# Three places for scaled projections, two gates finished at their units, a later place for one pair of sample rows, and other banks in the branch stage of a two-layer hybrid decoder

**Profiler page.** How to read it: one execution, slowest core, us unless ns; L and a number is a source line. 1 busy time by engine, 2 the same in 40 slices (tenths; PEclk the granted TensorE clock), 3 DMA queues, 4 the chain that set the end, 5 groups by cost and what they waited for, 6 DMA issues and landing times.

```text
span 1498.7 us, 30982 instructions
## 1 busy us (share of the span) xinstructions
PE 1466.2 (98%) x11388; PEld 1416.8 (95%) x11388; DVE 800.7 (53%) x1282; ACT 668.8 (45%) x1109; POOL 348.4 (23%) x349
## 2 busy tenths in 40 slices
PE   8999999989999999999999999999899999999997
PEld 8999999988878999999999999999797799999997
DVE  6555446745455755554455454475454467555443
ACT  6444344444553544434444444444445445444442
POOL 1322112211214332221122221131121153222200
PEclk9999999999999999999999999999999999999999
DMA  8985565977774778546788846769687547984563
GB/s 330 333 301 179 167 201 167 347 259 256 254 241 125 265 286 303 196 136 202 221 308 304 280 140 184 211 230 335 196 273 263 192 134 286 330 282 154 150 206 110
DMA packets 94979, 349.80 MB, mean 233 GB/s; under 512 B 12336, under 2 KB 23856, under 8 KB 92208
## 3 DMA queue, kind: packets, MB, share of 16 engines
q1 hardware_dynamic: 94752, 348.64, 69.4%
q10 hardware_dynamic: 144, 0.03, 0.0%
HBM read 343.51 MB, written 94.37 MB: 292 GB/s over the span
## 4 chain that ended last, share of the span: by engine, by line
PE 93%; POOL 2%; DVE 2%; issue 1%; ACT 1%; DVEq 0%; POOLq 0%; ACTq 0%
PE ps L625 28%; PE ps L626 28%; PE ps L627 28%; PE ps L870 2%; PE ps L884 2%; POOL ma L1552 1%; PE ps L721 1%; PE ps L806 1%; DVE e L1382 1%; PE ps L770 1%; PE ps L984 0%; POOL mlo L1555 0%; PE ps L731 0%; PE ps L795 0%; ACT e L1121 0%
## 5 line engine op out<-in xcount | busy, mean ns | idle before, releaser
L1219 DVE TENSOR_TENSOR wlo<-raw,whi 128x1024 fp32r<-128x1024 f32 (+2 forms) x414 | 483.7, 1169 | 381.8 <-ACT whi L1003 381.5
L625 PE MATMUL ps<-xhi,whi 128*128 128x320 f32 x2048 | 644.5, 315 | 3.0 <-DVE wlo L1219 2.6
L627 PE MATMUL ps<-xhi,wlo 128*128 128x320 f32 x2048 | 634.5, 310 | 0.0
L626 PE MATMUL ps<-xlo,whi 128*128 128x320 f32 x2048 | 634.5, 310 | 0.0
L1003 ACT ACTIVATE whi<-raw 128x1024 fp32r<-128x1024 f32 (+2 forms) x414 | 397.8, 963 | 307.4 <-PE ps L627 306.5
L625 PEld LDWEIGHTS ps<-xhi,whi 128*128 128x128 f32 x2048 | 386.1, 189 | 20.1 <-issue 19.0
L626 PEld LDWEIGHTS ps<-xlo,whi 128*128 128x128 f32 x2048 | 386.3, 189 | 0.4
L627 PEld LDWEIGHTS ps<-xhi,wlo 128*128 128x128 f32 x2048 | 386.1, 189 | 0.0
L625 PE MATMUL ps<-act_hi,whi 128*128 128x320 f32 x704 | 217.5, 309 | 0.0
L626 PE MATMUL ps<-act_lo,whi 128*128 128x320 f32 x704 | 217.5, 309 | 0.0
L627 PE MATMUL ps<-act_hi,wlo 128*128 128x320 f32 x704 | 217.5, 309 | 0.0
(11 more groups left out here) (149 smaller groups left out, 1204.8 us busy)
## 6 DMA issues: line engine op xcount, KB each, us to landing
out_new_a_sample<-in_cache_a SPq DMA_DIRECT2D x128, 510.0 KB, 5.5
raw<-in_ffn_gate SPq DMA_DIRECT2D x87, 512.0 KB, 3.7
raw<-in_ffn_up SPq DMA_DIRECT2D x87, 512.0 KB, 4.8
raw<-in_w_in SPq DMA_DIRECT2D x80, 512.0 KB, 4.5
kvc<-in_kcache SPq DMA_DIRECT2D x52, 512.0 KB, 6.2
kvc<-in_vcache SPq DMA_DIRECT2D x52, 512.0 KB, 4.7
raw<-in_ffn_down SPq DMA_DIRECT2D x64, 384.0 KB, 3.2
raw<-in_ffn_down SPq DMA_DIRECT2D x64, 320.0 KB, 3.0
```

The source lines that it names most:

```text
L625: pe.matmul(out, w0, hi, start=first, stop=False)
L626: pe.matmul(out, w0, lo, start=False, stop=False)
L627: return pe.matmul(out, w1, hi, start=False, stop=last)
L1219: nc.vector.tensor_tensor(wlo[:, (base + s) % RING, 0:tiles * P], raw[:, (base + s) % RAW, 0:tiles * P], whi[:, (base + s) % RING, 0:tiles ...
```

**Timings so far.**

| what | value |
|---|---|
| measured, median of 3 | 1500.5 us (1500.01 to 1501.58) |
| the profiled execution's own time | 1500.46 us |
| span of its trace | 1498.7 us |
| PE busy | 1466.2 us, 98% |
| DVE, ACT, POOL busy | 53%, 45%, 23% |
| chain of work that ended last | PE 93%, POOL 2%, DVE 2%, issue 1%, ACT 1% |
| mean DMA rate | 233 GB/s |
| one rounding of a full unit to `whi` (L1003), mean | 963 ns |
| one copy of a projection to `zs` (L1087), mean | 436 ns |

**Reference program.**

```python
D_MODEL, SEQ, DEPTH, DEC_BATCH, DEC_SEQ, PAST_LEN = 1024, 256, 2, 8, 8, 2048
def reference(...):
    for l in range(DEPTH):
        ...
        xp = xp + 0.5 * _swiglu(_rms(xp, norm_ffn1[l]), *f1)
        xs = xs + 0.5 * _swiglu(_rms(xs, norm_ffn1[l]), *f1)
        yp, bp = _mixer_prompt(_rms(xp, norm_mix[l]), *mw)
        ys, bs = _mixer_sample(_rms(xs, norm_mix[l]), (cache_a1[l], cache_a2[l], cache_a3[l]), cache_b[l], *mw)
        xp = xp + yp
        xs = xs + ys
        xp = xp + 0.5 * _swiglu(_rms(xp, norm_ffn2[l]), *f2)
        xs = xs + 0.5 * _swiglu(_rms(xs, norm_ffn2[l]), *f2)
        ...

def _swiglu(h, wg, wu, wd):
    return (jax.nn.silu(h @ wg) * (h @ wu)) @ wd
...
def _mixer_output(oa_list, la_list, ob, lb, ga, gb, sinks, w_ba, w_bb, w_out):
    ...
    merged = jax.nn.sigmoid(ga) * (oa @ w_ba) + jax.nn.sigmoid(gb) * (ob @ w_bb)
    return merged @ w_out
```

**Modification.**

- `t1` has three places instead of two, so POOL, when it scales projection n, waits for the user of n-3 and not of n-2.
- The sample rows' output steps X and W are not put behind a unit that has an O step, so those of the second half move from unit 38 to unit 39, the last.
- The branch stage's first unit goes to banks 3 and 4 and the second to 0 and 1. The wait for the last projection's copy moves from the first to the second branch unit; the first waits for the last scores' use instead.
- Gates 14 and 15 are finished (DVE) at their units and not inside the branch stage.
- At the start, DVE does one addition of 4x320 squares and not three additions, and PE sums the four remaining rows with four float32 products where it had one. ACT and DVE round the fifth weight unit ahead of the root and the reciprocal. The load of the constants is issued behind the loads of the first SwiGLU and not ahead of them.

```diff
--- before.py
+++ after.py
@@ -91,6 +91,7 @@
 SINKED = [i for i, _i in enumerate(ITEMS) if _i[0] in ("B", "SB")]
 KV_RING = 5
 KST = 3
+T1 = 3
 QK_GATES, QK_GATE0 = 12, 5
 ROWS_LATER = 3
 
@@ -133,7 +134,7 @@
                 if word[0] == "S" and part == parts(i) - 1:
                     norm.append(("N", i))
         for n in range(2):
-            if ("Y", SA0 + n) in steps and ("W", SA0 + n) not in steps:
+            if ("Y", SA0 + n) in steps and ("W", SA0 + n) not in steps and "O" not in BEATS.get(u, ""):
                 steps += [("X", SA0 + n), ("W", SA0 + n)]
                 low.append(("L", SA0 + n))
         steps += low
@@ -232,7 +233,7 @@
 BK_O = 7
 BK_DN = 4
 BK_WO = 5
-BK_BR = ((0, 1), (3, 4))
+BK_BR = ((3, 4), (0, 1))
 
 
 def build(nc, a):
@@ -291,7 +292,7 @@
 
             sts = sb("sts", [P, N_SA], F32, att)
             osb = sb("osb", [P, 2 * P], F32, att)
-            t1 = sb("t1", [P, 2, TOK], F32, att)
+            t1 = sb("t1", [P, T1, TOK], F32, att)
             cosr = sb("cosr", [P, TOK], F32, att)
             sinr = sb("sinr", [P, TOK], F32, att)
             mx = sb("mx", [P, 4], F32, att)
@@ -600,10 +601,11 @@
                     w = (a["ffn1_gate"], a["ffn1_up"])[n % 2]
                     cols = {"a": slice(0, HALF_UNIT), "b": slice(HALF_UNIT, UT * P), "w": slice(0, UT * P)}[part]
                     sp.dma_start(raw[:, n, cols], w[n // 2, :, cols]).then_inc(half_in[n] if part == "a" else raw_in[n], 16)
-            sp.dma_start(const[:, :], a["const"]).then_inc(const_in, 16)
-            sp.dma_start(sinks[:, :, :], a["sinks"]).then_inc(const_in, 16)
             for L in range(DEPTH):
                 ffn_loads(L, 0)
+                if L == 0:
+                    sp.dma_start(const[:, :], a["const"]).then_inc(const_in, 16)
+                    sp.dma_start(sinks[:, :, :], a["sinks"]).then_inc(const_in, 16)
                 mixer_loads(L)
                 ffn_loads(L, 1)
             for n in range(XPARTS):
@@ -694,7 +696,10 @@
                 if L == 0 and f == 0:
                     start_units()
                     gate_up(0, (2,))
-                    sum_squares(0)
+                    pe.wait_ge(tree_done, 1)
+                    for k in range(KD // 2):
+                        mm = pe.matmul(ps[:, BK_O, 0:TOK], ones[:, :], sq0[:, k, :], start=k == 0, stop=k == KD // 2 - 1)
+                    mm.then_inc(ms_ready, 1)
                     gate_up(0, (3,))
                 else:
                     first_units(L, U_GU[f], L * 3 + 2 * f, first_gate_up)
@@ -901,7 +906,7 @@
                         src = qk[:, qk_slot(*COLS[u]), :]
                         pe.wait_ge(rope_done, L * 17 + QK_UNITS.index(u) + 1)
                     else:
-                        src = t1[:, u % 2, :]
+                        src = t1[:, u % T1, :]
                         pe.wait_ge(t1_done, L * N_IN + u + 1)
                     if n >= 1:
                         pe.wait_ge(kvtok_done, L * 14 + n)
@@ -946,8 +951,10 @@
                     pe.wait_ge(wlo_done, L * NU + U_BR + m + RAW + 1)
                     if m == 0:
                         pe.wait_ge(s_olo, L * NI + NI)
-                        pe.wait_ge(zs_done, L * N_IN + N_IN)
+                        pe.wait_ge(s_masked, L * NI + NI)
                     else:
+                        if m == 1:
+                            pe.wait_ge(zs_done, L * N_IN + N_IN)
                         pe.wait_ge(taken, L * NR + R_BR + m + RING - 1)
                     for k in range(BR_TILES):
                         out = ps[:, ba if k < 2 else bb, 0:TOK]
@@ -1034,6 +1041,9 @@
 
             def ffn_act(L, f):
                 def gate_up(i, first, tiles):
+                    early = first and L == 0 and f == 0
+                    if early:
+                        round_unit(L, U_GU[f] + 4, i, 4, 0, tiles[0])
                     if first:
                         root(L * 3 + 2 * f)
                     for s in range(4):
@@ -1041,7 +1051,8 @@
                             act.wait_ge(taken, L * NR + i * 4 + R_GU[f] + s + RING + 1)
                             nc.scalar.activation(gate_s[:, s // 2, :], gate_s[:, s // 2, :], ACT.Silu)\
                                 .then_inc(silu_done, 1)
-                        round_unit(L, U_GU[f] + 4, i, 4, s, tiles[s])
+                        if not (early and s == 0):
+                            round_unit(L, U_GU[f] + 4, i, 4, s, tiles[s])
                         if s % 2 == 1:
                             act.wait_ge(prod_done, L * 2 * KF + i * 2 + f * KF + s // 2 + 1)
                             j = i * 2 + s // 2
@@ -1112,7 +1123,7 @@
                         if k == 0:
 
                             act.wait_ge(kvc_used, L * N_KV + 2 * CT)
-                        nc.scalar.activation(gate(k), t1[:, n % 2, :], ACT.Tanh, scale=0.5).then_inc(gtanh_done, 1)
+                        nc.scalar.activation(gate(k), t1[:, n % T1, :], ACT.Tanh, scale=0.5).then_inc(gtanh_done, 1)
                     elif kind == "S" and n[1] == parts(n[0]) - 1:
                         i = n[0]
                         segs = segments(i)[1]
@@ -1246,6 +1257,9 @@
 
             def ffn_vec(L, f):
                 def gate_up(i, first, tiles):
+                    early = first and L == 0 and f == 0
+                    if early:
+                        rest_unit(L, U_GU[f] + 4, i, 4, 0, tiles[0])
                     if first:
                         invert(L * 3 + 2 * f)
                     for s in range(4):
@@ -1255,7 +1269,8 @@
                             dve.wait_ge(actlo_done, L * 2 * KF + i * 2 + f * KF + s // 2 + 1)
                         nc.vector.tensor_tensor((gate_s, up_s)[s % 2][:, s // 2, :], ps[:, s, 0:TOK], rinv[:, :],
                                                 ALU.mult).then_inc(taken, 1)
-                        rest_unit(L, U_GU[f] + 4, i, 4, s, tiles[s])
+                        if not (early and s == 0):
+                            rest_unit(L, U_GU[f] + 4, i, 4, s, tiles[s])
 
                 def down(i, tail):
                     norm = L * 3 + 1 + 2 * f
@@ -1309,7 +1324,7 @@
                             nc.vector.tensor_tensor(sh[:, :], sh[:, :], sinr[:, :], ALU.mult).then_inc(shs_done, 1)
                             dve.wait_ge(shs_done, L * 17 + k + 1)
                             dve.wait_ge(t1_done, L * N_IN + n + 1)
-                            nc.vector.tensor_tensor(qk[:, qk_slot(*COLS[n]), :], t1[:, b, :], sh[:, :], ALU.add)\
+                            nc.vector.tensor_tensor(qk[:, qk_slot(*COLS[n]), :], t1[:, n % T1, :], sh[:, :], ALU.add)\
                                 .then_inc(rope_done, 1)
                             if COLS[n] == ("q", 3, 3):
                                 dve.wait_ge(rope_done, L * 17 + k + 1)
@@ -1345,8 +1360,7 @@
                                     strided(to, 5 * step_j + f0, ((step_b, 4), (step_j + 1, NT))), src)
                         mm.then_inc(qm_done, 1)
                     elif kind == "G":
-                        if G_UNITS.index(n) < 14:
-                            finish_gate(G_UNITS.index(n))
+                        finish_gate(G_UNITS.index(n))
                     elif kind == "S":
                         i, part = n
                         what, c, t = ITEMS[i]
@@ -1435,9 +1449,6 @@
                     nc.vector.tensor_tensor(mb[:, m % 2, :], ps[:, bb, 0:TOK], gate(2 * m + 1), ALU.mult)\
                         .then_inc(taken, 1)
                     rest_unit(L, U_BR + 4, 0, 0, m, BR_TILES if m < 4 else UT)
-                    if m in (2, 4):
-
-                        finish_gate(13 + m // 2)
                 for m in range(KD):
                     dve.wait_ge(unit_used, L * NU + U_WO + m + RING + 1)
                     add_to_x(L, BK_WO + m % 2, m, R_WO + m, 1.0)
@@ -1466,10 +1477,7 @@
             rest_unit(0, 0, 0, 0, 2, UT)
             dve.wait_ge(sq_done, KD)
             nc.vector.tensor_tensor(sq0[:, 0:4, :], sq0[:, 0:4, :], sq0[:, 4:8, :], ALU.add).then_inc(tree_done, 1)
-            dve.wait_ge(tree_done, 1)
-            nc.vector.tensor_tensor(sq0[:, 0:2, :], sq0[:, 0:2, :], sq0[:, 2:4, :], ALU.add).then_inc(tree_done, 1)
-            dve.wait_ge(tree_done, 2)
-            nc.vector.tensor_tensor(ssq[:, :], sq0[:, 0, :], sq0[:, 1, :], ALU.add).then_inc(ssq_done, KD + 1)
+            dve.sem_inc(ssq_done, KD + 1)
             rest_unit(0, 0, 0, 0, 3, UT)
             for L in range(DEPTH):
                 ffn_vec(L, 0)
@@ -1534,17 +1542,17 @@
                         continue
                     what, g, c = COLS[n]
                     pool.wait_ge(zs_done, L * N_IN + n + 1)
-                    if n >= 2:
-
-                        before = COLS[n - 2][0]
-                        if n - 2 in QK_UNITS:
-                            pool.wait_ge(rope_done, L * 17 + QK_UNITS.index(n - 2) + 1)
-                        elif before == "v":
```

(12 more changed lines are left out.)

**Forecast.** PE was taken to bound the kernel, busy 1466.2 of 1498.7 us, so only its waits could be won: 11.1 + 1.4 - 0.7 + 0.7 = 12.5 us, less 0.5 for the constants, giving 1488.5 us, between 1485.5 and 1493.5.

**Effect.** Faster: a run takes 1.1% less time than it did.

| | before | after |
|---|---|---|
| median | 1500.65 us (4 runs) | 1483.95 us (4 runs, 1482.46 to 1485.11) |
| ratio | 1 | 0.9888, 95% interval 0.9871 to 0.9905 |
| the profiled execution's own time, and span | 1500.46, 1498.7 us | 1482.46, 1480.7 us |
| mean granted TensorE clock, profiled execution | 0.994 | 0.998 |

The change saved 16.7 us at the median and 18.0 us between the two traces. The four executions after came in two pairs: 1482.46 and 1482.82 us at a mean clock of 0.998, 1485.08 and 1485.11 us at 0.996.

A forecast was written before the change was run, and what follows sets the result against it.

The forecast's parts named there:

- the largest term: In the mixers: the third place of `t1` removes 7.6 us of waits for value rows and 3.5 for the maximum, 11.1 us.
- The start: At the kernel's start: the 2.6 us wait for `wlo` goes, float32 sums cost 1.65 us more; 0.7 us won.
- the branch part: In and before the branch stage: gates 14 and 15 win 1.4 us, sample rows and banks cost 0.7 us net.
- my 12.0: Whole kernel: the summed gain of 12.5 us, less the 0.5 us added for the constants.
- the two gates moved out of the stage: Branch stage: gates 14 and 15 leave DVE's work there, where PE waited 2.1 us for `mb`; 1.4 us go.
- the later sample rows and the other banks: Around the branch stage: 2.1 us of `olo` and about 1.2 of `zs` waits go, about 2.0 per layer come; 0.7 lost.
- The constants: Ahead of the mixer's weights: their later load (1.25 MB) was charged 0.5 us.

**Why the time came out lower than predicted.**

I predicted 1488.5 us, no less than 1485.5, and the median is 1483.95 us. The direction and the largest term were right; the prediction left out one term, TensorE's clock.

**The main cause: the third place of `t1` removes a wait of nearly 4 us in each layer, and the slow stretch behind it.** With two places POOL could scale unit 13's projection only after PE had transposed unit 11's values in the middle of unit 14. That held the rotation, the scores' maximum, the exponentials and ACT's copy of value rows, for which PE waited: 8.1 us in two waits, plus 3.5 us in four for the maximum. With three places 0.7 us is left of the first and no row of the second, so 10.9 us of waits went where I had 11.1. The kernel before with the third place alone took 1487.29 us against 1500.26, 13.0 us less (10.2 to 15.2). The start alone won 1.9 us and the branch part alone lost 1.0, so the parts taken one by one give 13.9 of the 16.7 us. The kernels with one part each had falls of the clock that the changed kernel's trace lacks (one with the third place alone, two more with the branch part alone, 1.4 to 1.5 us each); that these make up the difference is likely and not shown.

**The step that failed: the price of a wait was taken as its idle time alone.** The sum took each wait at its length and had no term for TensorE's clock. In the trace before, each of the three longest waits (2.6 us at the start, 3.9 and 4.2 us in the mixers) is followed by about 3.4 us at a granted clock of 0.50, that is 1.2 instead of 2.4 GHz, in which products start 0.27 us apart and not 0.15. Stretches with the same work took 6.01 us before and 4.51 after; I read the list of waits and never the clock by stretch. Three falls of 1.5 us are 4.5 us, most of the 6.0 us by which the traces differ from my 12.0. That the idle time takes the clock down is shown for the two waits in the mixers: in three traces all six of them, left idle, had a fall behind them, and with useless matmuls in them, while the value products still waited for the same copy, the clock stayed at 1.00. With the three waits filled so, the kernel before took 1496.84 us, ratio 0.9978 (0.9968 to 0.9987), 3.4 us less. At the start it is less sure: with the start as it was and only the third place or only the branch part changed, the wait was 2.1 us and the clock stayed at 1.00 behind it. The Trainium skill, page "TensorE: Matmul & The Clock Gate", Part 1, says that the array's clock is gated to 1.2 or 2.4 GHz by how busy the engine has lately been; these traces agree, with a granted clock of 0.50 behind the long idle waits and 1.00 in the dense work between them.

**The start was forecast at 0.7 us; the traces show 2.5.** The wait of 2.6 us for the fifth unit's remainder went and the four float32 sums cost 2.15 us in place of 0.55, as counted; the fall of the clock behind the wait in the trace before, 1.5 us, is most of the difference. Alone this part took 1498.39 us against 1500.26 (0.5 to 3.3 us less).

**The branch part: the waits were sized nearly right, the risk was not seen.** I had 1.4 us won by the two gates moved out of the stage, less 0.7 net for the later sample rows and the other banks, so 0.7 us. Between the traces it is 1.3 us: each layer loses 0.3 us ahead of the stage (a wait of 1.91 us, forecast as 2.0) and wins 0.9 in it. But the new wait can take the clock down by itself: done alone, this part took 1501.26 us against 1500.26, ratio 1.0007 (0.9997 to 1.0016), with a fall of 1.4 to 1.5 us behind the wait in both layers of its profile. So this part as a whole has no gain of its own that was shown. The later place of the sample rows may well be a loss: with it alone undone in the changed kernel, a wait of 1.03 us stands in place of the 1.91, and one execution took 1480.19 us at a mean clock of 0.998, 2.3 us below the changed kernel's fastest. The medians, 1482.5 and 1483.95 us, don't part the two kernels, and the clock fell behind the 1.03 us wait too, in both layers of that profile. In the changed kernel I read the pair of executions at 1485.1 us (mean clock 0.996) beside the pair at 1482.6 us (0.998) as the same fall; with the wait filled by useless matmuls four executions stayed within 1481.5 to 1482.1 us. No trace of an execution at 1485.1 us exists, so this remains a supported reading and is not shown. By it the median saved 16.7 us and the traces 18.0 because the trace is of an execution without a fall there.

**The constants cost nothing.** I had added 0.5 us for their later transfer. From the mixer's sum of squares to the first cached keys it is 31.98 us in both traces.

The sum between the two traces: 10.9 us of waits in the mixers, 3.0 of clock there, 2.5 at the start with its clock, 1.3 in and before the branch stage, 17.7 of 18.0 us.

**What to carry to other kernels.**

Where PE is the limit, read the granted clock in the windows behind each of its long waits before a change is priced: here each wait of 3.9 to 4.2 us cost 1.5 us more than its length, and shorter ones did so in some executions. Where one buffer serves users of several kinds, find the user that lets go last (here PE's transposes, in the middle of a unit three later), since a place more frees the whole queue behind it. A change that puts two small waits of PE together into one longer one can lose through the clock what it wins elsewhere.

**What the runs showed of the hardware.**

- A fall isn't sure behind a shorter wait. All six waits of 3.9 to 4.2 us had one. At the start 2.61 us in the kernel before was followed by one, 2.10 us with the branch part alone and 2.11 us with the third place alone were not. The wait of 1.91 us was followed by one in both layers with the branch part alone and by none in the changed kernel's profile.
- A much shorter wait sufficed at times. A wait of 1.03 us ahead of the sample rows' output, behind about 2 us of products with 64 or fewer weight columns, went with a fall in both layers of the changed kernel with the sample rows back at unit 38 and in one layer each with the third place alone and with the waits filled; in the kernel before and with the start alone it went with none. The waits of 1.05 to 1.08 us for `mb` in the branch stage, behind products of 128 weight columns, had none in the kernel before.
- The mean clock of an execution and its time go together (1480.19 us at 0.998, 1483.45 at 0.996 for the same program). The same page of the Trainium skill, Part 1, calls the number of slow matmuls at the start of a kernel run-variable; here the mean clock varies from execution to execution with slow stretches in the middle.
- Each fall cost about the same, 1.4 to 1.6 us, behind waits of 1.03, 1.91, 2.61, 3.87 and 4.23 us.
